# Memory attention: scores ahead of the W_o product, turned probabilities ahead of the router's rows, values ahead of the router

**Profile.** How to read it: one execution, slowest core, us unless ns; L and a number is a source line. 1 busy time by engine, 2 the same in 40 slices (tenths; PEclk the granted TensorE clock), 3 DMA queues, 4 the chain that set the end, 5 groups by cost and what they waited for, 6 DMA issues and landing times.

```text
span 9764.5 us, 145524 instructions
## 1 busy us (share of the span) xinstructions
PE 9096.3 (93%) x43664; PEld 7051.4 (72%) x43665; DVE 6981.1 (71%) x11348; ACT 5257.4 (54%) x7987; POOL 714.8 (7%) x667
## 2 busy tenths in 40 slices
PE   8989979987799699679999999999999999999995
PEld 6768868873487578557777777777777777777774
DVE  4444445553487466478888888888888888888885
ACT  2223336661222344227666676666766667666674
POOL 1100000000110000000000000000000000000001
PEclk9999989998899899789999999999999999999998
DMA  8421133334343322112333233332343343333233
GB/s 291 147 85 73 71 109 124 123 125 165 111 165 129 129 97 99 53 73 88 125 124 129 86 127 105 127 107 86 128 134 116 93 139 126 106 106 128 86 128 89
DMA packets 282743, 1135.77 MB, mean 116 GB/s; under 512 B 43891, under 2 KB 53222, under 8 KB 242726
## 3 DMA queue, kind: packets, MB, share of 16 engines
q1 hardware_dynamic: 161238, 734.21, 20.4%
q0 software_dynamic: 68720, 245.96, 10.2%
q10 hardware_dynamic: 52704, 154.62, 4.5%
HBM read 2748.02 MB, written 297.71 MB: 312 GB/s over the span
## 4 chain that ended last, share of the span: by engine, by line
PE 55%; DMA 1%; issue 0%; ACT 0%; POOLq 0%; DVE 0%; POOL 0%; ACTq 0%; DVEq 0%
PE ex_hps L3021 25%; PE ex_yps L3021 17%; PE ex_hps L3033 11%; PE ex_tps L3009 3%; DMA out<-ex_y,ex_to 1%; DMA ex_xg<-x_rows,ex_idx 0%; ACT ex_to L2859 0%; DMA ex_gt<-slot_gates 0%; POOLq L2659 0%; DVE ex_y L2969 0%; ACT ex_xT_hi L2870 0%; POOLq L2814 0%; POOL ex_tbl L2784 0%; POOLq L2801 0%; ACTq L2859 0%
## 5 line engine op out<-in xcount | busy, mean ns | idle before, releaser
L2929 DVE TENSOR_TENSOR ex_w_lo<-ex_w,ex_w_hi 128x1024 fp32r<-128x1024 f32 x1800 | 2078.0, 1217 | 50.9 <-ACT ex_w_hi L2846 40.4
L2846 ACT ACTIVATE ex_w_hi<-ex_w 128x1024 fp32r<-128x1024 f32 x1800 | 1842.1, 1055 | 292.4 <-PE ex_hps L3021 260.7
L2936 DVE TENSOR_TENSOR ex_w_lo<-ex_w,ex_w_hi 128x1024 fp32r<-128x1024 f32 x1192 | 1431.2, 1221 | 88.7 <-ACT ex_w_hi L2854 14.8
L2854 ACT ACTIVATE ex_w_hi<-ex_w 128x1024 fp32r<-128x1024 f32 x1192 | 1266.7, 1063 | 333.4 <-PE ex_hps L3021 226.5
L3021 PE MATMUL ex_hps<-ex_w_hi,ex_xT_hi 128*128 128x512 f32 x3600 | 1123.2, 393 | 0.0
L3021 PE MATMUL ex_hps<-ex_w_lo,ex_xT_hi 128*128 128x512 f32 x3600 | 1111.9, 390 | 0.0
L3021 PE MATMUL ex_hps<-ex_w_hi,ex_xT_lo 128*128 128x512 f32 x3600 | 1108.9, 389 | 0.0
L3033 PE MATMUL ex_hps<-ex_w,ex_xT 128*128 128x512 f32 x2400 | 1056.6, 593 | 2.1 <-ACT ex_xT_hi L2870 1.6
L3033 PEld LDWEIGHTS ex_hps<-ex_w,ex_xT 128*128 128x128 f32 x2400 | 455.7, 190 | 518.3 <-issue 505.0
L3021 PEld LDWEIGHTS ex_hps<-ex_w_hi,ex_xT_lo 128*128 128x128 f32 x3600 | 675.9, 188 | 144.1
L3021 PEld LDWEIGHTS ex_hps<-ex_w_lo,ex_xT_hi 128*128 128x128 f32 x3600 | 675.8, 188 | 142.4
(11 more groups left out here) (460 smaller groups left out, 14013.3 us busy)
## 6 DMA issues: line engine op xcount, KB each, us to landing
ex_w<-in_exp_w SPq DMA_DIRECT2D x648, 2048.0 KB
ex_w<-in_exp_w SPq DMA_DIRECT2D x644, 1024.0 KB
ex_b<-in_exp_b SPq DMA_DIRECT2D x162, 1024.0 KB
ex_b<-in_exp_b SPq DMA_DIRECT2D x161, 512.0 KB
dl_qkv<-z_rows SPq DMA_DIRECT2D x96, 512.0 KB
mx_h<-h_rows SPq DMA_DIRECT2D x66, 512.0 KB, 4.3
p_x<-in_x_prompt SPq DMA_DIRECT2D x64, 512.0 KB
out<-in_cache_swa_k SPq DMA_DIRECT2D x8, 4080.0 KB
```

The lines of the kernel that those rows point to most:

```text
L2846: act.activation(w_hi[:, u % RING, :], unit1(u), ACT.Copy).then_inc(u1_hi, 1)
L2854: act.activation(w_hi[:, (U1 + k) % RING, :], w2_sb[:, k, :], ACT.Copy).then_inc(u2_hi, 1)
L2929: dve.tensor_tensor(w_lo[:, u % RING, :], unit1(u), w_hi[:, u % RING, :], ALU.subtract).then_inc(u1_lo, 1)
L2936: dve.tensor_tensor(w_lo[:, (U1 + k) % RING, :], w2_sb[:, k, :], w_hi[:, (U1 + k) % RING, :], ALU.subtract).then_inc(u2_lo, 1)
```

**Starting point.**

| what | us |
|---|---|
| median of three runs | 9771.94 (9771.83 to 9774.07) |
| profiled execution, its own time | 9766.06 |
| its span | 9764.5 |
| W_o products of the stage, first and last start | 3308.8 and 4078.5 |
| stretch 3340 to 3960 us: TensorE busy | 590.32 of 620.00 |
| the same stretch: VectorE busy, ScalarE busy | 387.45, 304.31 |
| one tile: start of xn at 3599.24 and, a tile later, at 3620.86 | 21.62 |
| TensorE, one tile: eight transposes of h, of xn or of the probabilities | 1.09 each |
| TensorE, one tile: four transposes of q | 0.60 |
| TensorE, one tile: router products, value products | 1.94, 2.03 |
| TensorE, one tile: scores | 1.89 |

**Reference program.**

```python
def memory_and_moe(h, mk, mv, p):
    hn = rmsnorm(h, p['norm2'])
    q = rmsnorm((hn @ p['mem_w_q']).reshape(*lead, MEM_HEADS, MEM_HEAD_DIM), p['mem_q_g'])
    s = jnp.einsum('blhd,bmhd->bhlm', q, mk) * (MEM_HEAD_DIM ** -0.5)    # 4 heads x 128
    pr = jax.nn.softmax(s, axis=-1)
    o = jnp.einsum('bhlm,bmhd->blhd', pr, mv)
    h = h + o.reshape(*lead, MEM_WIDTH) @ p['mem_w_o']
    return h + moe(rmsnorm(h, p['norm3']), p)
...
    logits = (xb @ p['router_w'] + p['router_b'])                        # 32 experts
    top_v, top_i = lax.top_k(logits, TOP_K)
    gates = jax.nn.softmax(top_v, axis=-1)
```

**Patch.** In the three programs the blocks of one step take another order; no instruction is added, removed or resized. TensorE turns q before h, makes the scores before the W_o product, turns the probabilities before xn, and multiplies the values before the router. ScalarE turns out `qT` before `hT_hi`, makes the exponentials before the squares of h and h2, and evacuates `pT` before `xT`. VectorE takes the maxima right after `hT_lo`, and divides the probabilities before it adds the W_o product to `h2`.

```diff
--- before.py
+++ after.py
@@ -2077,13 +2077,16 @@
                     act.wait_ge(ev["y_ready1"], r.back1)
                     act.activation(oT_hi[:, :, :], m_ps[:, :].rearrange("p (k r) -> p k r", r=P), ACT.Copy
                                    ).then_inc(ev["oT_hi"], 1)
-                if b:
-                    take_h(s)
                 if c:
                     act.wait_ge(ev["q_turned"], t.now)
                     act.wait_ge(ev["scored"], t.back1)
                     act.activation(qT[:, :, :], s_ps[0][:, :].rearrange("p (k r) -> p k r", r=P), ACT.Copy
                                    ).then_inc(ev["qT_ready"], 1)
+                if b:
+                    take_h(s)
+                if c and not is_sample(t):
+                    act.wait_ge(ev["p_turned"], t.back1)
+                    exps(P, ev["max_ready"], t.now).then_inc(ev["exps_done"], 1)
                 if b and not is_sample(s):
                     square_h(s.next)
                 if e:
@@ -2095,9 +2098,6 @@
                     act.activation(sq[:, :], h2[:, r.p, :], ACT.Square, accum_out=ss[:, 0:1]
                                    ).then_inc(ev["h2_summed"], 1)
                     act.dma_start(Y[r.t], h2[:, r.p, :]).then_inc(y_stored[r.p], 16)
-                if c and not is_sample(t):
-                    act.wait_ge(ev["p_turned"], t.back1)
-                    exps(P, ev["max_ready"], t.now).then_inc(ev["exps_done"], 1)
                 if d:
                     act.wait_ge(ev["xn_ready"], r.now)
                     act.dma_start(XN[r.t], xn[:, r.p, :]).then_inc(xn_stored[r.p], 16)
@@ -2105,6 +2105,13 @@
                     act.wait_ge(ev["q_ready"], s.now)
                     act.wait_ge(ev["rms_ready"], s.now)
                     act.activation(qsq[:, :], q_ps[:, :], ACT.Square).then_inc(ev["q_squared"], 1)
+                if c and not is_sample(t):
+                    act.wait_ge(ev["p_turned"], t.now)
+                    act.wait_ge(ev["o_ready"], t.back1)
+                    for j in range(2):
+                        ins = act.activation(pT[:, 2 * j:2 * j + 2, :, :],
+                                             s_ps[j][:, :].rearrange("p (h c r) -> p h c r", h=2, c=NC), ACT.Copy)
+                    ins.then_inc(ev["pT_ready"], 1)
                 if d:
                     act.wait_ge(ev["x_turned"], r.now)
                     act.wait_ge(ev["lg_ready"], r.back1)
@@ -2112,13 +2119,6 @@
                         ins = act.activation(xT[:, 4 * j:4 * j + 4, :], t_ps[j][:, :].rearrange("p (k r) -> p k r", r=P),
                                              ACT.Copy)
                     ins.then_inc(ev["xT_ready"], 1)
-                if c and not is_sample(t):
-                    act.wait_ge(ev["p_turned"], t.now)
-                    act.wait_ge(ev["o_ready"], t.back1)
-                    for j in range(2):
-                        ins = act.activation(pT[:, 2 * j:2 * j + 2, :, :],
-                                             s_ps[j][:, :].rearrange("p (h c r) -> p h c r", h=2, c=NC), ACT.Copy)
-                    ins.then_inc(ev["pT_ready"], 1)
                 if b and not is_sample(s):
                     scale_h(s.next)
                 if d:
@@ -2231,6 +2231,8 @@
                                                 t_ps[j][:, :].rearrange("p (k r) -> p k r", r=P),
                                                 hT_hi[:, 4 * j:4 * j + 4, :], ALU.subtract)
                     ins.then_inc(ev["hT_ready"], 1)
+                if c and not is_sample(t):
+                    maxima(P, ev["scored"], t.now, ev["p_ready"], t.back1).then_inc(ev["max_ready"], 1)
                 if e:
                     dve.drain()
                     dve.wait_ge(rt_stored[o.p], o.dma)
@@ -2240,6 +2242,12 @@
                     dve.drain()
                     dve.tensor_scalar(rt[:, o.p, 0:4], gt[:, 0:4], gt[:, 6:7], None, ALU.mult
                                       ).then_inc(ev["rt_ready"], 1)
+                if c and not is_sample(t):
+                    dve.wait_ge(ev["exps_done"], t.now)
+                    dve.reciprocal(sst[:, 3, :], sst[:, 2, :])
+                    dve.drain()
+                    dve.tensor_tensor(pr[:, :, :], pr[:, :, :], across(sst[:, 3, :], NMEM), ALU.mult
+                                      ).then_inc(ev["p_ready"], 1)
                 if d:
                     dve.wait_ge(h2_loaded[r.p], r.dma)
                     for j in range(2):
@@ -2247,8 +2255,6 @@
                         ins = dve.tensor_tensor(h2[:, r.p, j * HD:(j + 1) * HD], y_ps[j][:, :],
                                                 h2[:, r.p, j * HD:(j + 1) * HD], ALU.add)
                     ins.then_inc(ev["h2_ready"], 1)
-                if c and not is_sample(t):
-                    maxima(P, ev["scored"], t.now, ev["p_ready"], t.back1).then_inc(ev["max_ready"], 1)
                 if d:
                     dve.wait_ge(ev["h2_summed"], r.now)
                     inverse_rms(dve, ss[:, 1:2], ss[:, 0:1], D, (tmp[:, 0, 0:1], tmp[:, 1, 0:1]))
@@ -2257,12 +2263,6 @@
                     dve.wait_ge(xn_stored[r.p], r.dma)
                     dve.scalar_tensor_tensor(xn[:, r.p, :], h2[:, r.p, :], ss[:, 1:2], g3r[:, :], ALU.mult, ALU.mult
                                              ).then_inc(ev["xn_ready"], 1)
-                if c and not is_sample(t):
-                    dve.wait_ge(ev["exps_done"], t.now)
-                    dve.reciprocal(sst[:, 3, :], sst[:, 2, :])
-                    dve.drain()
-                    dve.tensor_tensor(pr[:, :, :], pr[:, :, :], across(sst[:, 3, :], NMEM), ALU.mult
-                                      ).then_inc(ev["p_ready"], 1)
                 if b:
                     heads_and_next(s)
                 if d:
@@ -2361,17 +2361,22 @@
 
             def step(s, b, c, d, e):
                 t, r = s.prev, s.prev.prev
+                if c:
+                    pe.wait_ge(ev["q_scaled"], t.now)
+                    pe.wait_ge(ev["pT_ready"], t.back1)
+                    for j in range(MH):
+                        ins = pe.transpose(s_ps[0][:, j * P:(j + 1) * P], q[:, t.p, j * MD:(j + 1) * MD], ident[:, :])
+                    ins.then_inc(ev["q_turned"], 1)
                 if b:
                     pe.wait_ge(ev["hs_ready"], s.now)
                     if e:
                         pe.wait_ge(ev["lg_taken"], s.prev.prev.prev.now)
                     turn8(hs).then_inc(ev["h_turned"], 1)
                 if c:
-                    pe.wait_ge(ev["q_scaled"], t.now)
-                    pe.wait_ge(ev["pT_ready"], t.back1)
-                    for j in range(MH):
-                        ins = pe.transpose(s_ps[0][:, j * P:(j + 1) * P], q[:, t.p, j * MD:(j + 1) * MD], ident[:, :])
-                    ins.then_inc(ev["q_turned"], 1)
+                    pe.wait_ge(ev["qT_ready"], t.now)
+                    if not is_sample(t):
+                        pe.wait_ge(ev["exps_done"], t.back1)
+                        scores(P, kT).then_inc(ev["scored"], 1)
                 if d:
                     pe.wait_ge(w_split, 2 * MH)
                     pe.wait_ge(ev["oT_ready"], r.now)
@@ -2379,30 +2384,19 @@
                     for j in range(2):
                         split_products(y_ps[j], (oT_hi, oT_lo), (wm_hi, wm_lo), MH, j * HD
                                        ).then_inc(ev[f"y_ready{j}"], 1)
-                if c:
-                    pe.wait_ge(ev["qT_ready"], t.now)
-                    if not is_sample(t):
-                        pe.wait_ge(ev["exps_done"], t.back1)
-                        scores(P, kT).then_inc(ev["scored"], 1)
                 if b:
                     pe.wait_ge(w_split, MH)
                     pe.wait_ge(ev["hT_ready"], s.now)
                     pe.wait_ge(ev["q_scaled"], s.back1)
                     split_products(q_ps, (hT_hi, hT_lo), (wq_hi, wq_lo), KD, 0).then_inc(ev["q_ready"], 1)
+                if c and not is_sample(t):
+                    pe.wait_ge(ev["p_ready"], t.now)
+                    turn_p(P, s_ps).then_inc(ev["p_turned"], 1)
                 if d:
                     pe.wait_ge(ev["xn_ready"], r.now)
                     if not b:
                         pe.wait_ge(ev["lg_taken"], r.back1)
                     turn8(xn[:, r.p, :]).then_inc(ev["x_turned"], 1)
-                if c and not is_sample(t):
-                    pe.wait_ge(ev["p_ready"], t.now)
-                    turn_p(P, s_ps).then_inc(ev["p_turned"], 1)
-                if d:
-                    pe.wait_ge(wr_in, 16)
-                    pe.wait_ge(ev["xT_ready"], r.now)
-                    for k in range(KD):
-                        ins = pe.matmul(t_ps[0][:, 0:NE], xT[:, k, :], wr_sb[:, k, :], start=(k == 0), stop=(k == KD - 1))
-                    ins.then_inc(ev["lg_ready"], 1)
                 if c and not is_sample(t):
                     pe.wait_ge(ev["pT_ready"], t.now)
                     pe.wait_ge(ev["oT_ready"], t.back1)
```

(8 more changed lines are left out.)

**Forecast.** TensorE was taken to set the attention stage's pace. Added waits of 1.2 and 1.2 us less 1.3 us removed gave +1.1 us a tile, about +34 us over 31 steps, trimmed to +30: 9802 us, range 9782 to 9818 us.

**After the run.** Run time stayed within half a per cent, up by 0.19%.

| | us |
|---|---|
| before, median of 12 runs | 9770.3 (9766.31 to 9775.63) |
| with the change, median of 12 runs | 9789.78 (9774.64 to 9794.59) |
| ratio, 95% interval | 1.0019 (1.0012 to 1.0027) |

The kernel became about 19 us slower (12 to 26 us by the interval). The forecast was 9802 us, with a range of 9782 to 9818 us.

What follows compares the result with a forecast made beforehand.

Steps and rivals of the forecast that it cites:

- this wait in the new order: Scores at the next step's start wait for qT behind the gates' exponential; TensorE idle about 1.2 us a tile.
- The second wait: Values start about 2.4 us after the late xn; turning xn covers 1.2 us, leaving TensorE idle about 1.2 us a tile.
- the removed waits: TensorE's waits ahead of W_o (0.80 us) and of turning the probabilities (0.53 us) both go: about -1.3 us a tile.
- +1.1 us a tile: Attention loop's net change: two added waits of 1.2 us each less 1.3 us removed; about +34 us over 31 full steps.
- only about 1 us a tile could be won by order: Attention stage: TensorE is busy 590 of 620 us and a tile takes 21.62 us, so reordering can win only about that.
- a little off its sum for the first and last steps: Reduction from about +34 to about +30 us, for the first and last steps and for waits counted twice.

**Why the prediction was right in sign and range, and too high by 12 us.**

**The cause of the slowdown.** The change made the kernel about 19 us slower, and a tile of the loop 0.48 us longer (21.43 to 21.91 us); the forecast was 30 us for the kernel. The cause is the place of one short instruction in ScalarE's queue. The change puts the router's products last in TensorE's step and the scores near the front of the next one. The scores need the evacuated queries (qT), and ScalarE evacuates them behind the exponential of the gates, which needs the top-4 of the logits that have only just been multiplied. With that one exponential moved behind the evacuation, the kernel took 9751.6 us instead of 9789.8 us, and a tile 20.76 us instead of 21.91 us. In the kernel before, the same move took a tile from 21.43 to 20.74 us. So the exponential's place costs 1.15 us a tile in the new order and 0.69 us in the old one, and the difference of 0.46 us is the slowdown of the loop: with the exponential out of the way both orders take the same time, 20.74 and 20.76 us a tile. The prediction had named this wait in the new order and sized it at 1.2 us, and the trace has 1.21 us.

**The second wait.** The prediction said that the values would wait about 1.2 us behind the turned xn (the normed rows for the router), because ScalarE sends the late xn before it squares the queries and evacuates the probabilities (pT). The trace shows 1.10 us. Two sizes inside this step were too large and nearly offset each other: the values start 2.1 us after the end of xn, not 2.4, and turning xn takes 1.04 us in the trace of the kernel after (1.09 us before), not 1.2. Moving the square ahead of that store took 0.49 us a tile off (9775.6 us), so the queue's order is about half of it. The rest is that the evacuation of 1.08 us can't start before the probabilities are turned, and TensorE has only the turn of xn, 1.04 us, to fill it with. This wait is about as long as the three that the new order removes besides the one ahead of the W_o product (0.53, 0.51 and 0.20 us).

**The step that failed.** The term of the sum that was mis-sized is that of the removed waits. The prediction had 0.80 us ahead of the W_o product and 0.53 us ahead of turning the probabilities, 1.3 us in all. The trace of before had two more that the new order removes: 14.7 us in 29 steps for xn and 5.9 us for the scaled h, together 0.71 us a tile (stretch 3340 to 3960 us). All four come to 2.05 us (59.3 us in the 28.9 tiles of the stretch), and the waits that came to 2.43 us (68.9 us in 28.3 tiles). The difference is +0.4 us a tile, and +0.48 us was measured (21.43 to 21.91 us), where the prediction had +1.1 us. Over thirty tiles that is 14.4 us, where +1.1 us a tile gives 33 us. That the two small waits count in full is seen in what is left of a tile when all waits of the weight loads are taken off: 19.4 us before the change and 19.5 us after it. Without the two small ones it would be 20.1 us before.

The idle time of TensorE would have misled here. It rose from 1.03 to 1.85 us a tile, by 0.8 us, while the tile grew by 0.48 us: with the same instructions TensorE's busy time fell from 20.4 to 20.1 us a tile, since a matmul can count as under way while the next weight load already waits (the four waits of before are 59.3 us of the weight loads, but 26.5 us of the matmuls). For the same reason the prediction's remark that only about 1 us a tile could be won by order was too low: with the exponential and the square of the queries both moved the new order took 20.26 us a tile, 1.17 us less than the kernel before.

**Why the time still fell into the range.** The range, 9782 to 9818 us, was wide enough on its lower side, and only just: with the 14.4 us of the loop alone the kernel would have come to about 9785 us, an estimate. That it came to 9790 us, nearer to the forecast, owes something to parts that the prediction did not count, which is luck. In the profiled pair the sample tile behind the loop took 110.3 us instead of 100.5 us, with the same number of TensorE instructions. These are the windows from one xn to the next, of the kernel before, of the one after, and of the one after with only the router's products put back ahead of the values (stretch, length, busy time of each engine; the granted clock is third from the end):

```profile
3983.69:4084.21 100.52, 73.97 (x370) 57.70 (x370) 35.85 (x88) 28.55 (x87) 2.89 (x4) 0.74 0.16 53
```

```profile
3997.29:4107.62 110.33, 83.44 (x370) 64.37 (x370) 35.84 (x88) 28.55 (x87) 2.89 (x4) 0.67 0.14 48
```

```profile
3993.79:4089.66 95.87, 68.84 (x370) 53.30 (x370) 35.87 (x89) 28.55 (x87) 2.89 (x4) 0.78 0.17 55
```

The tile's length goes with TensorE's granted clock: 0.67, 0.74 and 0.78 for 110.3, 100.5 and 95.9 us. The change does not touch the order of this tile's eight sequences. The prediction took a little off its sum for the first and last steps; in this pair of executions the part behind the loop added time instead. Whether the change makes the low clock there more frequent was not tried, and stays open. It speaks against it that the kernel before with only the exponential moved also shows 110.0 us there, at a clock of 0.67.

**What the new order is worth.** In the old order the same exponential held up the evacuation of the head outputs, and with it the W_o product: with it moved, the wait ahead of that product fell from 0.80 to 0.14 us a tile. A tile then takes 20.74 us (old order) and 20.76 us (new). With the square of the queries moved too, the old order stays at 20.75 us (9748.5 us) and the new one goes to 20.26 us (9729.4 us, ratio to the kernel before 0.9957, 0.994 to 0.9973). So the new order is worth 0.5 us a tile once both blocks are moved, and the place of these two blocks in ScalarE's queue had turned that into a loss.

The Trainium skill, page "Trainium Architecture — The Big Picture", section "Inside one NeuronCore", has it that each engine follows an instruction stream of its own and that engines meet only at semaphores. This case agrees: the same exponential, with the same work and the same semaphore, no longer held up the scores once it stood behind the evacuation of the queries in ScalarE's stream.

**What to carry to other kernels.**

When blocks are reordered on the engine that sets the pace, list every wait of that engine in the profile before, small ones too, and put the removed and the new ones side by side: here the two small ones, 0.71 us a tile together, took more than half off the expected loss. Count the waits of the weight loads, not the idle time of the matmuls. Then follow each new consumer back through the feeding engine's own queue: a short instruction that waits for something late (here a 0.3 us exponential over four numbers) holds up every evacuation behind it, and belongs behind all that the pacing engine needs next. Before a new order is given up, try it with such blocks moved: here the loss of 0.5 us a tile became a gain of 1.2 us against the kernel before. And make the same moves in the old order, to see what the new one is worth: 0.7 us of that gain comes there too.

**What the runs showed of the hardware that was not expected.**

With the router's products put back ahead of the values, TensorE stood still for 1.27 us a tile (36.7 us in 29 times) ahead of them, where the kernel with the change stood 0.82 us ahead of the values and 1.08 us ahead of the scores in one step read closely. In 13 of thirty steps the granted clock of the step was then 0.92, and in the other 17, with the same wait, it was 1.00. In one long step it was 1.00 up to the router's products, a mean of 0.64 over the 4.8 us behind them, and 1.00 again after that, and sixteen value products took 3.26 instead of 2.03 us. That step was 22.6 us long, the one ahead of it 21.7 us. In the traces of the kernels before and after, the stretch from 3340 to 3960 us has a granted clock of 1.00.

The Trainium skill, page "TensorE: Matmul & The Clock Gate", section "What's actually happening", gives TensorE's clock two levels, 1.2 and 2.4 GHz. By that the mean of 0.64 is a mixture of the two levels, mostly the lower one. The trace agrees with such a mixture, as 3.26 us lie between 2.03 us and twice that.

The sample tile's length varied between 95.87 and 110.33 us over the profiled executions of this study, at clocks of 0.78 to 0.67. A difference of 10 us between two single runs of this program can come from there alone.
